# A decoder kernel: the second lead block's remainder on GpSimd, and four changes of order in its stages

**Profiler page.** The page is one execution under the profiler, slowest core; times in us unless marked ns, Lnnn a source line. Parts: engine busy times, 40 slices in busy tenths (PEclk is TensorE's granted clock), DMA queues, the critical chain, the costliest instruction groups (busy, mean ns, idle before and its releaser), DMA issues.

```text
span 2253.2 us, 42372 instructions
## 1 busy us (share of the span) xinstructions
PE 2172.7 (96%) x15414; PEld 1947.1 (86%) x15428; DVE 1471.9 (65%) x2790; ACT 1020.5 (45%) x1734; POOL 40.4 (2%) x40
## 2 busy tenths in 40 slices
PE   8999999999999999999998879999999999999999
PEld 7998997899889977899897547889888999999998
DVE  5557996655645556655675555989887666666665
ACT  4335775433433446433551343337634444444443
POOL 0000000000000000000000000110000000000000
PEclk9999999999999999999999989999999999999999
DMA  6555653455475534455431014443576666655554
GB/s 215 186 188 176 215 170 124 159 193 178 158 279 185 194 114 143 160 193 177 162 92 32 19 52 140 146 141 141 179 240 225 215 213 205 206 187 187 185 188 137
DMA packets 107550, 377.28 MB, mean 167 GB/s; under 512 B 11760, under 2 KB 17664, under 8 KB 107072
## 3 DMA queue, kind: packets, MB, share of 16 engines
q1 hardware_dynamic: 102848, 354.88, 47.7%
q0 software_dynamic: 4608, 21.15, 3.0%
HBM read 362.29 MB, written 13.69 MB: 167 GB/s over the span
## 4 chain that ended last, share of the span: by engine, by line
PE 88%; DVE 6%; ACT 2%; DMA 2%; DVEq 1%; issue 1%; ACTq 0%; POOL 0%; SPq 0%
PE bank L350 68%; PE bank L379 8%; PE bank L2495 3%; PE bank L1609 3%; DVE u_lo L565 1%; DVE w_lo L302 1%; DMA ring<-in_w 1%; ACT w_hi L297 1%; PE bank L598 1%; PE bank L616 0%; PE bank L2126 0%; DMA ring<-in_ssm_in 0%; DVE arena L1980 0%; DMA ring<-in_rwkv_in 0%; PE bank L876 0%
## 5 line engine op out<-in xcount | busy, mean ns | idle before, releaser
L302 DVE TENSOR_TENSOR w_lo<-ring,w_hi 128x1024 fp32r<-128x1024 f32 x581 | 702.6, 1222 | 423.2 <-ACT w_hi L297 420.5
L297 ACT ACTIVATE w_hi<-ring 128x1024 fp32r<-128x1024 f32 x581 | 605.9, 1057 | 635.1 <-PE bank L350 555.1
L350 PE MATMUL bank<-u_hi,w_hi 128*128 128x256 f32 x2568 | 730.7, 285 | 9.1 <-DVE w_lo L302 9.1
L350 PE MATMUL bank<-u_lo,w_hi 128*128 128x256 f32 x2568 | 728.4, 284 | 0.0
L350 PE MATMUL bank<-u_hi,w_lo 128*128 128x256 f32 x2568 | 728.4, 284 | 0.0
L350 PEld LDWEIGHTS bank<-u_hi,w_hi 128*128 128x128 f32 x2568 | 493.9, 192 | 20.3 <-DVE w_lo L302 8.0
L350 PEld LDWEIGHTS bank<-u_lo,w_hi 128*128 128x128 f32 x2568 | 494.1, 192 | 7.4 <-issue 0.5
L350 PEld LDWEIGHTS bank<-u_hi,w_lo 128*128 128x128 f32 x2568 | 494.0, 192 | 0.0
L350 PE MATMUL bank<-w_hi,x_hi 128*128 128x512 f32 x992 | 392.1, 395 | 8.2 <-DVE x_lo L1087 4.0
L350 PE MATMUL bank<-w_lo,x_hi 128*128 128x512 f32 x992 | 390.1, 393 | 0.0
L350 PE MATMUL bank<-w_hi,x_lo 128*128 128x512 f32 x992 | 387.6, 391 | 0.0
(11 more groups left out here) (312 smaller groups left out, 1758.9 us busy)
## 6 DMA issues: line engine op xcount, KB each, us to landing
ring<-in_w SPq DMA_DIRECT2D x264, 512.0 KB, 3.6
ring<-in_expert_u SPq DMA_DIRECT2D x128, 512.0 KB, 3.5
ring<-in_expert_v SPq DMA_DIRECT2D x128, 512.0 KB, 4.2
ring<-in_ssm_in SPq DMA_DIRECT2D x40, 512.0 KB, 4.4
gate_dram<-con SPq DMA_DIRECT2D x16, 576.0 KB, 2.8
arena<-gate_dram POOLq DMA_DIRECT2D x9, 1024.0 KB, 8.7
ring<-in_ssm_out SPq DMA_DIRECT2D x16, 512.0 KB, 3.8
ring<-in_w_o SPq DMA_DIRECT2D x16, 512.0 KB, 3.7
```

The costliest lines, as they stand in the source:

```text
L297: act.activation(w_hi[slot][:, :], ring[slot][:, :], ACT.Copy).then_inc(hi_made[slot], 1)
L302: dve.tensor_tensor(w_lo[slot][:, :], ring[slot][:, :], w_hi[slot][:, :].bitcast(F32), ALU.subtract).then_inc(freed[slot], 1)
L350: mm = pe.matmul(out, left[a], right[b], start=start and n == 0, stop=stop and n == 2, skip_group_check=True)
```

**Starting point.**

- median of 3 runs: 2259.36 us
- the profiled execution: 2254.98 us, span 2253.2 us
- mean granted clock of TensorE: 0.991
- TensorE busy: 2172.7 us (96%)
- VectorE busy: 1471.9 us (65%)
- ScalarE busy: 1020.5 us (45%)
- GpSimd busy: 40.4 us (2%)
- chain that ended last, by engine: PE 88%, DVE 6%, ACT 2%, DMA 2%

**Computes.**

```python
def first_block(x, ...):      # norms, gains and conv left out here
    h = swiglu_half_step(x)   # ffn0: h + 0.5 * (silu(u @ w1) * (u @ w3)) @ w2, u = rmsnorm(h)
    h = h + mamba2_mixer(rmsnorm(h))              # ssm
    h = swiglu_half_step(h)                       # ffn1
    h = swiglu_half_step(h)                       # ffn2
    k, v = shared_kv(h)                           # kv, of ffn2's input
    h = h + sliding_window_attention(h, k, v, rel_bias)   # attn
    return swiglu_half_step(h)                    # ffn3
def second_block(x, ...):
    p = rms_norm(x) @ w_in
    y_b = rwkv7_group(p[..., MLA_COLS:])          # rwkv
    y_a = mla_group(p[..., :MLA_COLS])            # mla: 8 heads, q and k normed and rotated
    x = x + concatenate([y_a, y_b]) @ w_o         # mix
    return x + peer_ffn(rms_norm(x))              # peer
```

**Change tried.** Its parts: (1) in ssm, ffn1, ffn2, ffn3 and rwkv GpSimd makes the remainder of the second lead block, and VectorE goes from u_hi straight to u_lo; (2) the ssm stage makes the first two x_hi and x_lo of its output product earlier; (3) the bias table is spread by sixteen transfers from DRAM to DRAM, one after the other, in place of two through `bias_all` on the chip; (4) rwkv loads its tiles 4 to 6 before the two lora weights, and only these wait for u_lo; (5) in mla the work on a pair of heads is ordered by head, and outputs and their square sums use other banks.

```diff
 LEAD_AFTER_ROOTS = ("ffn3",)
+POOL_LEADS = ("ssm", "ffn1", "ffn2", "ffn3", "rwkv")
...
                 dve.drain()
-                lead_vector(dve, s, slice(0 if s == stages[0] else 1, 2))
+                if s not in POOL_LEADS:
+                    lead_vector(dve, s, slice(0, 2))
                 for q in (0, 2, 1, 3):
                     lo(q)
...
-        bias_all = area(8192, 16, 384)
...
                 conv_silu(G, 4, 5)
+                if G == GROUPS - 1:
+                    left_hi(0)
+                    left_hi(1)
                 evict(G, 9)
...
             decay_exps(GROUPS - 1)
-            for b in range(6):
+            for b in range(2, 6):
                 left_hi(b)
...
             lo(s + 2)
+            left_lo(0)
+            left_lo(1)
             times_dt(G)
             causal_products(G)
-            left_lo(0)
-            left_lo(1)
...
             pool.dma_start(line_dram, bias_line[0:16, :]).then_inc(S("line_moved"), 16)
-            pool.wait_ge(S("line_moved"), 16)
-            pool.dma_start(bias_all[:, :, :], line_dram.unsqueeze(0).broadcast_to([P, 16, 384])).then_inc(S("line_moved"), 16)
-            pool.wait_ge(S("line_moved"), 32)
-
-            pool.dma_start(bias_dram.rearrange("h (p y) -> p h y", p=P), bias_all[:, :, :]).then_inc(S("line_moved"), 16)
+            for head in range(16):
+                pool.wait_ge(S("line_moved"), 16 * (head + 1))
+                pool.dma_start(bias_dram[head:head + 1, :].rearrange("h (p y) -> h p y", p=P),
+                               line_dram[head:head + 1, :].unsqueeze(1).broadcast_to([1, P, 384])).then_inc(S("line_moved"), 16)
...
-            sp.wait_ge(S("line_moved"), 48)
+            sp.wait_ge(S("line_moved"), 16 * 17)
...
             for k in range(4):
                 load(sp, k, io["rwkv_in"][IN_TILES[k], :, :], "rwkv")
-            u_split_ready(sp, "rwkv")
-            sp.dma_start(w_wa, io["w_wa"]).then_inc(S("lora_loaded"), 16)
-            sp.dma_start(w_g, io["w_g"]).then_inc(S("lora_loaded"), 16)
             for k in range(4, 14):
                 slot, stage, i, nth = in_place(k)
                 load(sp, slot, io["rwkv_in"][IN_TILES[k], :, :], stage, i, nth)
+                if k == 6:
+                    u_split_ready(sp, "rwkv")
+                    sp.dma_start(w_wa, io["w_wa"]).then_inc(S("lora_loaded"), 16)
+                    sp.dma_start(w_g, io["w_g"]).then_inc(S("lora_loaded"), 16)
...
-            head_squares(pe, 0)
+            head_squares(pe, 0, 0)
+            head_squares(pe, 0, 1)
...
-                if i >= 2:
-                    pe.wait_ge(S("mo_ready"), i - 1)
...
         def head_values(pe, i):
+            if i >= 2:
+                pe.wait_ge(S("mo_ready"), i - 1)
             for tt in range(TT):
...
+        def head_squares(pe, i, a):
+            pe.wait_ge(S("mqk_squared"), 2 * i + a + 1)
+            if a == 1:
+                pe.wait_ge(S("mv_out"), i + 1)
+            pe.matmul(head_banks(i)[3 - a][Q_, :], C("ones", 0, QK)[Q_, :], qk_sq[Q_, a, :], start=True,
+                      stop=True).then_inc(S("mqk_summed"), 1)
...
+            def turn_halves(i, a):
+                pe.wait_ge(S("mqk_normed"), 2 * i + a + 1)
...
-                    out, vs = group(i)[0][a * HD:(a + 1) * HD, :], slice(a * HD, (a + 1) * HD)
+                    out, vs = group(i)[3][a * HD:(a + 1) * HD, :], slice(a * HD, (a + 1) * HD)
...
+            turn_halves(0, 0)
             for i in range(4):
                 more = i < 3
+                if i and more:
+                    head_queries(pe, i + 1, 0)
+                turn_halves(i, 1)
+                if i:
+                    output_squares(i - 1)
+                scores(i, 0)
+                if not i:
+                    head_queries(pe, 1, 0)
                 if more:
-                    for a in range(2):
-                        head_queries(pe, i + 1, a)
-                        head_keys(pe, i + 1, a)
+                    head_keys(pe, i + 1, 0)
+                scores(i, 1)
+                if more:
                     head_values(pe, i + 1)
+                    head_squares(pe, i + 1, 0)
+                    head_queries(pe, i + 1, 1)
+                    head_keys(pe, i + 1, 1)
                 turn_probs(i)
                 if more:
-                    head_squares(pe, i + 1)
+                    head_squares(pe, i + 1, 1)
+                    turn_halves(i + 1, 0)
                 outputs(i)
-                if more:
-                    turn_halves(i + 1)
-                output_squares(i)
-                if more:
-                    scores(i + 1)
+            output_squares(3)
...
+            def exps(i, a):
+                act.wait_ge(S("m_max"), 2 * i + a + 1)
+                for n, cols in enumerate(blocks):
+                    ins = act.activation(m_prob[:, a, cols], m_prob[:, a, cols], ACT.Exp,
+                                         bias=m_stat[:, a, 1, n:n + 1], accum_out=m_stat[:, a, 2, n:n + 1])
+                ins.then_inc(S("mp_exp"), 1)
+
             for i in range(4):
-                for a in range(2):
-                    act.wait_ge(S("m_max"), 2 * i + a + 1)
-                    for n, cols in enumerate(blocks):
-                        ins = act.activation(m_prob[:, a, cols], m_prob[:, a, cols], ACT.Exp,
-                                             bias=m_stat[:, a, 1, n:n + 1], accum_out=m_stat[:, a, 2, n:n + 1])
-                    ins.then_inc(S("mp_exp"), 1)
                 if i < 3:
-                    for a in range(2):
-                        square_head(act, i + 1, a)
+                    square_head(act, i + 1, 0)
+                exps(i, 0)
+                if i < 3:
                     keep_values(act, i + 1)
+                exps(i, 1)
+                if i < 3:
+                    root_head(act, i + 1, 0)
+                    square_head(act, i + 1, 1)
                 for a in range(2):
                     act.wait_ge(S("mp_turned"), 2 * i + a + 1)
                     act.activation(m_prob_t[:, a, :], group(i)[3 - a][:, 0:384], ACT.Copy).then_inc(S("mp_out"), 1)
                 if i < 3:
-                    for a in range(2):
-                        root_head(act, i + 1, a)
+                    root_head(act, i + 1, 1)
                 act.wait_ge(S("mo_done"), i + 1)
-                act.activation(mo_sq, group(i)[0][:, 0:T], ACT.Square).then_inc(S("mo_squared"), 1)
+                act.activation(mo_sq, group(i)[3][:, 0:T], ACT.Square).then_inc(S("mo_squared"), 1)
                 act.wait_ge(S("mo_summed"), i + 1)
-                rstd(act, mo_root, group(i)[1][:, 0:T], HD, stat[:, 14:15]).then_inc(S("mo_rooted"), 1)
+                rstd(act, mo_root, group(i)[2][:, 0:T], HD, stat[:, 14:15]).then_inc(S("mo_rooted"), 1)
...
+            def scale_head(i, a):
+                dve.wait_ge(S("mqk_rooted"), 2 * i + a + 1)
+                for n, gain in enumerate(("g_qnorm", "g_knorm")):
+                    cols = slice(n * T, (n + 1) * T)
+                    ins = dve.scalar_tensor_tensor(qk_norm[Q_, a, cols], group(i)[a][Q_, cols], V(gain)[Q_, :],
+                                                   qk_root[Q_, a, cols], ALU.mult, ALU.mult)
+                ins.then_inc(S("mqk_normed"), 1)
+                dve.drain()
+
+            def turn_head(i, a):
+                dve.tensor_tensor(two(qk_cos[Q_, a, :]), two(qk_norm[Q_, a, :]), twice(cos_t), ALU.mult)
+                dve.wait_ge(S("mqk_turned"), 2 * i + a + 1)
+                dve.tensor_tensor(two(qk_sin[Q_, a, :]), two(group(i)[3 - a][Q_, :]), twice(sin_t), ALU.mult)
+                dve.drain()
+                dve.tensor_tensor(qk_rope[Q_, a, :], qk_cos[Q_, a, :], qk_sin[Q_, a, :], ALU.add).then_inc(S("mqk_ready"), 1)
+
+            for a in range(2):
+                scale_head(0, a)
+            for a in range(2):
+                turn_head(0, a)
...
                 if i < 3:
-                    queries_keys(i + 1)
+                    for a in range(2):
+                        scale_head(i + 1, a)
+                        turn_head(i + 1, a)
                 dve.wait_ge(S("mo_rooted"), i + 1)
-                dve.scalar_tensor_tensor(mix_all[:, i, :], group(i)[0][:, 0:T], V("g_out", i, i + 1), mo_root, ALU.mult,
+                dve.scalar_tensor_tensor(mix_all[:, i, :], group(i)[3][:, 0:T], V("g_out", i, i + 1), mo_root, ALU.mult,
                                          ALU.mult).then_inc(S("mo_ready"), 1)
...
             for s in stages:
+                if s in POOL_LEADS:
+                    lead_vector(pool, s, slice(1, 2))
                 if s in POOL:
                     POOL[s](pool)
...
```

More of the change, by code:

```diff
@@ L2142, in head_values @@
             mm.then_inc(S("mv_done"), 1)
-        def head_squares(pe, i):
-            for a in range(2):
[L2146 to L2150, removed]
+        def head_squares(pe, i, a):
[4 more added lines that the diff above has]
```

(64 more changed lines are left out.)

**Predicted.** TensorE was taken to set the time, busy 2172.7 of 2253.2 us. Five parts of 4, 3.5, 3, 2.5 and 6 us summed to 19 us, cut to 17.5, giving 2242 us, range 2233 to 2252.

**After the run.** The edit saved 1.5% of the run time.

The changed kernel takes 2223.72 us (median of 5 runs, 2223.05 to 2227.96) against 2259.36 us before: 35.6 us less, a ratio of 0.9845 with a 95% interval of 0.9831 to 0.986. The forecast was 2242 us, so the change brought twice what was forecast.

What follows compares the result with a forecast made beforehand.

Steps and rivals of the forecast that it cites:

- GpSimd's remainder: At five stage changes, TensorE's wait for the activation split shrinks by about 0.8 us each, GpSimd finishing in time: 4 us.
- The first x_hi and x_lo of the ssm output product: State-space stage: made ahead of the last decay exponentials, they remove about 3.5 us of a 4.0 us TensorE wait.
- The bias table in sixteen small transfers: Third feed-forward: small transfers spare the weight loads; 3.5 us of w_lo waits lie beside the large ones; 3 us gained.
- The order of loads in rwkv: Rwkv: the fifth tile's load is hidden and the 3.6 us w_lo wait goes, but VectorE limits what follows; 2.5 us.
- The order of the heads in mla: Latent attention: one half's squares, roots and rotation overlap the other's projection; some 2 us off three passes, 6 us in all.
- The 1.5 us taken off the sum for new waits: Whole kernel: some of the 19 us sum turns into other waits, so only 17.5 us is taken off.
- The feared other side: GpSimd delays VectorE's h updates, head order adds 5 us, transfers stall weight loads 7 us: 2264 us; chance of slower 0.03.

**Why the prediction was near on the waits and wrong on the time.**

The main cause of the measured outcome: TensorE's waits went, 22.9 us of the 27.0 us between the two traces, and with the waits of 3 to 4 us went stretches behind them in which TensorE ran at its lower clock, so that the same matmuls took 4.1 us less. The forecast was 2242 us, a gain of 17.5 us, and the gain was 35.6 us. The forecast counted the waits and did not mention the clock at all. Of the 18.1 us that it missed, 5.4 are waits counted too small, 4.1 are busy time, and 8.6 lie between the medians and the two traced executions.

- **The step that failed: a wait was taken to cost its length.** With the 4.0 us wait of the ssm output product left in the kernel before and filled with 15 matmuls of zeros, the granted clock over it was 1.00 in place of 0.87, the product behind it took 11.16 us in place of 12.77, and the kernel took 2253.84 us in place of 2257.74. With that wait put back into the changed kernel, the stage grew by 6.5 us, 3.8 idle and 2.7 busy. Where a row shows less than 1.00, TensorE spends part of the stretch at 1.2 and not at 2.4 GHz. The Trainium skill, "TensorE: Matmul & The Clock Gate", section "Why this matters for your kernels", warns of just this, that idle gaps between bursts of matmuls drop the array to half rate; the runs with this 4.0 us wait agree. Short waits had no such price: behind the 0.8 us wait for u_lo in ffn1 the kernel before kept a granted clock of 1.00.
- **How much of the gain that is.** In the two traces 22.9 us of 27.0 is idle time of TensorE and 4.1 us is busy time for the same matmuls. The medians are 8.6 us further apart than the traces. What goes with it is the clock again: both traces have a mean granted clock of 0.991, but the changed kernel's other four runs had 0.993 or 0.994 and took 2223.05 to 2225.59 us. The kernel before, in 20 later runs, took 2255.7 us on average at 0.991, 2257.1 at 0.990, 2259.2 at 0.989, 2260.3 at 0.988 and 2263.2 at 0.987. The 4.1 us is shown by the traces; that the 8.6 us is all clock is what the runs' clocks point to, and not shown stage by stage, as those runs left no trace. Why the changed kernel had the higher clock in four of five runs stays open.
- **GpSimd's remainder, 4 us forecast, right in kind.** u_lo starts 1.1 us earlier (4.8 us into ffn1 in place of 5.9) and a wait of 0.8 us goes at each of five stage changes. ffn1 and ffn3, where nothing else changed, are 1.1 us shorter, so it is 5.3 us in the traces; with the remainder back on VectorE the kernel took 2229.88 us, 6.2 us more. Nothing waited for a block that GpSimd made, so it was done in time, as the prediction had it.
- **The first x_hi and x_lo of the ssm output product, made earlier, 3.5 us forecast.** The wait went from 4.0 to 0.2 us, right on the wait. With this part alone undone, the kernel took 2230.09 us, 6.4 us more: the missing part is the clock.
- **The bias table in sixteen small transfers in place of two large ones, 3 us forecast.** The waits beside the two large transfers were 4.4 us, 3.5 for w_lo and 0.9 for x_lo, and all of it went; the second was overlooked. With the two large transfers back the kernel took 2231.99 us, 8.3 us more, and 2.3 us of ffn2's growth is busy time at a lower clock.
- **The order of loads in rwkv, 2.5 us forecast, the largest miss of a part.** The forecast cut the 3.6 us wait to 2.5 because VectorE would limit what follows. VectorE does limit a stretch there, but TensorE's waits for it in rwkv are the same in both traces (3.8, 3.2, 3.0, 1.7 and 0.8 us), so the whole 3.6 us went. The 27 us around the wait had a granted clock of 0.87 before, and the same length at this place has 1.00 in the changed kernel. With the two lora weights in front again the kernel took 2233.06 us, 9.3 us more, and in its trace rwkv was 6.9 us longer, about half waits and half busy time.
- **The order of the heads in mla, 6 us forecast as 2 us off each of three passes.** Right on the waits: TensorE's idle time in the stage was 18.3 to 18.8 us in three traces of the old order and 12.2 to 12.7 us in five of the new one. From the third pair to the fourth the step fell from 18.6 to 14.3 us, 2.2 us of it idle and 2.1 us busy time, as the granted clock over it was 0.91 and then 0.99. The 18.6 us that the forecast started from held such a stretch: the first six projections of the third pair took 2.56 us and those of the fourth 1.30 us, and the granted clock over the former was 0.50. At an equal mean clock the stage is 8.6 to 9.4 us shorter; with the old order back the kernel took 2232.82 us, in runs from 2226.41 to 2236.3 us.
- **The 1.5 us taken off the sum for new waits had nothing behind it.** No new wait of that size appears. What did grow by a like amount is the stretch behind mix, 1.8 us longer and 1.7 of it busy time, which is the clock and not a wait.
- **The feared other side did not come.** Four of GpSimd's five passes do fall on VectorE's updates of h, and the updates take 0.69 us each as before. The Trainium skill, "GPSIMD Engine Reference", section "Key points", says the two engines share their SBUF interfaces and contend where VectorE runs in a two-port mode or has two SBUF inputs; the updates read one input from PSUM, and no slower VectorE instruction shows here. In "GPSIMD Engine Reference", section "Engine selection", the Trainium skill has GpSimd about twice as slow as VectorE on two inputs, and the trace agrees: 2416 ns against 1223 ns. The sixteen transfers were done over 110 us before the attention used the table (the last was issued at 679.5 us and lands within 6.8 us; the first load from it is at 798.1 us), and TensorE waited for no weight block in that stage.

The five parts, each undone alone, cost 6.2, 6.4, 8.3, 9.3 and 9.1 us, 39.3 us together against 35.6 us for the whole. The medians of four or five runs differ by some us from one set to the next (the kernel before: 2259.36, 2257.74 and 2257.23 us), so the parts need not add up closer than that, and nothing here shows that they help each other.

**What to carry to other kernels.**

Where TensorE sets the time, price a gap of some microseconds (here 3 to 4) at its length plus what the product behind it loses to the lower clock (1.6 us here, with the gap filled for comparison): read the granted clock of that stretch before the sum is made, and compare busy time for the same matmul count with an undisturbed stretch. If a gap can't be closed, matmuls of zeros in it give back the second part. Compare whole kernels by medians and stages by several traces, as one trace may have a low clock where the other has not.

**What the runs showed of the hardware that was not expected.**

A gap of 4.0 us in front of 48 wide matmul steps cost a further 1.6 to 2.8 us: they took 12.77 us before and 13.92 us with the gap put back into the changed kernel, against 11.16 us with the gap filled.

The lower clock also comes in places where no wait was added, and not in every trace. 128 small matmuls of the rwkv recurrence took 5.68 us in the trace of the kernel before and 7.36 us in that of the changed one, each behind the same 2.0 us of idle time; the granted clock from 1186 to 1196 us was 0.83 in the latter. It is not the change that did this. The kernel before with only the ssm wait filled, whose rwkv is that of the kernel before, took 7.36 us there, and the changed kernel with only the bias table put back took 5.68 us. The chains, first the kernel before, then the changed one, then the filled one:

```profile
1210.61 5.68 PE bank L1609 x128
```

```profile
1186.68 7.36 PE bank L1613 x128
```

```profile
1206.78 7.36 PE bank L1610 x128
```

So a difference of 1.7 us in one stage of one pair of traces can be the clock alone. From the end of mix to the steady part of the expert stage the changed kernel and four of the five kernels with one part taken back took 250.1 to 250.3 us, while the fifth (ssm put back) took 248.1 us and the kernel before 248.4 us; in the first 15 us of it the granted clock was 0.89 in the changed kernel and 1.00 in the one before. Why it falls in these places stays open.
